# Four more column pairs by seven products, other fills for the attention, and a new beginning in a gated decoder layer

## What was changed

The two pairs of c_gate tiles, the pair of m_gate and the pair of m_q leave the direct stream and become four further pairs of the seven-product stage. Their results (with silu applied to the gates) are stored to a scratch in DRAM and read back when the attention wants them. The fill of the attention shrinks from 256 to 192 steps: the heads' q, k and v, then six tiles of branch A's last product, two to four steps per unit by a table. The memory attention takes the other A tiles, B and six tiles of C, eight steps per unit. What remains for the end is two C tiles and eight M tiles in place of eight C and eight M; the adds of M's tiles go from VectorE to GpSimd. The beginning takes x and W row block by row block, four accumulations side by side, with the matmuls ordered hi·hi, hi·lo, lo·hi, where it took one whole column tile after the other. The hardware loops over the pairs of heads are unrolled, and branch A's convolution is spread over more pairs.

```diff
     PAIRS = ([("a_v", 0), ("a_u", 0), ("a_v", 1), ("a_u", 1)]
              + [(name, i) for i in range(2) for name in ("b_c", "b_h", "b_gate", "b_b")]
+             + [("c_gate", 0), ("c_gate", 1), ("m_gate", 0), ("m_q", 0)]
              + [("g", i) for i in range(4 * DT // 2)] + [("a_gate", 0), ("a_gate", 1)])
+    SILU = ("c_gate", "m_gate")
...
+    KEPT = {"c_gate": 0, "m_gate": CT, "m_q": CT + MP}
...
     S_C = 3
-    S_M = S_C + 4 * CT
-    S_P = S_M + 1
+    S_P = S_C + 3 * (CT - 1)
     BR_A, BR_B, BR_C, BR_M = 0, 1, 2, 3
-    P_TILES = ([(BR_A, dt) for dt in range(DT)] + [(BR_B, dt) for dt in range(DT)] + [(BR_C, 0), (BR_C, 1)]
-               + [(BR_M, dt) for dt in range(DT)] + [(BR_C, dt) for dt in range(2, DT)])
+    P_TILES = [(br, dt) for br in (BR_A, BR_B, BR_C, BR_M) for dt in range(DT)]
     S_END = S_P + len(P_TILES)
     TILE = {S_P + n: bd for n, bd in enumerate(P_TILES)}
     S_OF = {bd: s for s, bd in TILE.items()}
...
+    S_M = S_P + 6
+    IN_M = 16
+    UNITS = 2 * NT
...
+    C_FILL = [(s, h, k) for s in range(S_C, S_M) for h in range(2) for k in range(tile_k(s))]
+    C_COUNT = ([3] * UNITS, [3] * UNITS, [4] * 10 + [2] * 4 + [3] * 2, [3, 3, 2] * 5 + [2])
+    FILL_AT, HALF_AT, SPLIT_AT, at = {}, {}, {0: [S_C + 1]}, 0
+    for g in range(UNITS * CT):
+        n = C_COUNT[g // UNITS][g % UNITS]
+        FILL_AT[g] = (at, at + n)
+        for s, h, k in C_FILL[at:at + n]:
+            if k == tile_k(s) - 1:
+                HALF_AT.setdefault(g + 1, []).append((s, h))
+                if h == 1:
+                    SPLIT_AT.setdefault(g + 1, []).append(s + 2)
...
-        count = (8, 8, 8, 8, 8, 8, 6, 6, 16, 16, 14, 14, 16, 16, 14, 14, 16, 16, 14, 14)[u - 4]
+        count = (8, 8, 8, 8, 8, 8, 6, 6, 11, 11, 11, 11, 16, 12, 12, 12, 12, 12, 12, 12, 12, 12, 12, 0)[u - 4]
...
-        M_FILL = [(S_M, h, k, KT) for h in range(2) for k in range(KT)]
-        M_FILL += [(s, h, k, CT) for s in range(S_P, S_P + IN_M) for h in range(2) for k in range(CT)]
+        M_FILL = [(s, h, k, CT) for s in range(S_M, S_M + IN_M) for h in range(2) for k in range(CT)]
...
+            for k in range(KH):
+                load_x11(k)
+                for u in range(2):
+                    sp.dma_start(w_pair[u][:, k, :], pair_src(u, k, k + 1, 0, 2 * P).rearrange("p k c -> p (k c)")
+                                 ).then_inc(s_x11[k], 16)
+            load_x21(0)
+            load_first(4)
+            load_x21(1)
+            for e in range(5, 8):
+                load_first(e)
...
+                if name in SILU or name == "m_q":
+                    if name in SILU:
+                        sp.wait_ge(s_sg, SG_NO[u])
+                    else:
+                        sp.wait_ge(s_sum, SUM_NO[u, 3])
+                    sp.wait_ge(s_xfree[u % 2], u // 2)
+                    n = KEPT[name] + 2 * i
+                    sp.dma_start(s_dram[n:n + 2, :, :].rearrange("n p t -> p n t"),
+                                 slot[u % 2][:, :, :]).then_inc(s_gst[u % 2], 16)
...
+            def load_sg(c):
+                sp.wait_ge(s_zpre, c)
+                sp.dma_start(sg[:, :], s_dram[c, :, :]).then_inc(s_sgl, 16)
...
-            for g in range(8):
-                u, n, h = g // 2 % 2, g % 2, g // 4
-                for k in range(KT):
-                    e = 4 * u + 2 * n + k // KH
-                    if h == 0 and k % KH == 0:
-                        pe.wait_ge(s_elo, e + 1)
-                    if g == 0 and k in (0, 2, KH):
-                        pe.wait_ge(s_xbl, k // 2 + 1)
-                    if g == 4 and k % KH == 0:
-                        pe.wait_ge(s_xbl, 4 + k // KH)
-                    w_h, w_l = first_w(e)
-                    nc.tensor.matmul(bank(g), w_h[:, k % KH, :], xT_hi[:, h, k, :], start=k == 0, stop=False)
-                    nc.tensor.matmul(bank(g), w_h[:, k % KH, :], xT_lo[:, h, k, :], start=False, stop=False)
-                    mm = nc.tensor.matmul(bank(g), w_l[:, k % KH, :], xT_hi[:, h, k, :], start=False, stop=k == KT - 1)
-                mm.then_inc(s_grp, 1)
+            for k in range(KH):
+                for part in range(3):
+                    for g in range(4):
+                        w, x = ((ring_hi, xT_hi), (ring_hi, xT_lo), (ring_lo, xT_hi))[part]
+                        if g == 0 and part < 2:
+                            pe.wait_ge((s_xbh, s_xbl)[part], k + 1)
+                        if g % 2 == 0 and part != 1:
+                            pe.wait_ge((s_ehi, s_elo)[part // 2], 2 * k + g // 2 + 1)
+                        nc.tensor.matmul(bank(g), w[:, g, k, :], x[:, 0, k, :], start=part == 0 and k == 0, stop=False)
+            def first_half(g, q):
+                h, e = g // 4, g % 4 + 4 * q
+                w_h, w_l = first_w(e)
+                for w, x, part in ((w_h, xT_hi, 0), (w_h, xT_lo, 1), (w_l, xT_hi, 2)):
+                    for k in range(KH):
+                        if h == 0 and k == 0 and part != 1:
+                            pe.wait_ge((s_ehi, s_elo)[part // 2], KH + e + 1)
+                        if g == 0 and part < 2 and k % 2 == 0:
+                            pe.wait_ge((s_xbh, s_xbl)[part], KH + k // 2 + 1)
+                        if g == 4 and k == 0 and part < 2:
+                            pe.wait_ge((s_xbh, s_xbl)[part], KH + 3 + q)
+                        mm = nc.tensor.matmul(bank(g), w[:, k, :], x[:, h, KH * q + k, :],
+                                              start=h == 1 and q == 0 and part == 0 and k == 0,
+                                              stop=q == 1 and part == 2 and k == KH - 1)
+                if q == 1:
+                    mm.then_inc(s_grp, 1)
+            for g in range(4):
+                first_half(g, 1)
+            for g in range(4, 8):
+                for q in range(2):
+                    first_half(g, q)
...
+            def fill(n0, n1):
+                for s, h, k in C_FILL[n0:n1]:
                     if k == 0:
-                        pe.wait_ge(s_pjfree, 2 * (s + d) + h - 1)
-                    k_steps(s + d, j + d, h, k, k + 1, h)
+                        pe.wait_ge(s_pjfree, 2 * s + h - 1)
+                    if s < S_P:
+                        k_steps(s, h, k, k + 1, h)
+                    else:
+                        p_steps(s, h, k, k + 1, h)
...
             def pair(c, last):
-                s = 4 * c
-                turn_v(c)
                 for u in range(UNITS):
-                    cut = 4 * u + (3 if u == 0 else 2)
-                    stream_part(s + S_C, S_C, 4 * u, cut)
+                    n0, n1 = FILL_AT[UNITS * c + u]
+                    part = (n0 + n1 + 1) // 2
+                    fill(n0, part)
+                    if u == 1:
+                        turn_v(c)
                     turn(c, u)
                     if u + 2 < UNITS or not last:
                         scores(c, u + 2)
-                    stream_part(s + S_C, S_C, cut, 4 * u + 4)
+                    fill(part, n1)
                     if u % 2 == 0 and u:
                         weigh(c, u // 2 - 1)
                 weigh(c, UNITS // 2 - 1)
...
-            with pe.Fori(0, CT - 1) as c:
-                pair(c, False)
-            pair(CT - 1, True)
+            for c in range(CT):
+                pair(c, c == CT - 1)
...
-            act.wait_ge(s_xr["11a"], 16)
-            x_hi(1, xT_hi[:, 0, 0:2, :], r11[:, 0:2, :])
-            first_hi_make(0)
-            act.wait_ge(s_xr["11b"], 16)
-            x_hi(2, xT_hi[:, 0, 2:4, :], r11[:, 2:4, :])
-            first_hi_make(1)
-            act.wait_ge(s_xr["21"], 16)
-            x_hi(3, xT_hi[:, 0, KH:KT, :], r21[:, :, :])
-            first_hi_make(2)
-            first_hi_make(3)
+            for k in range(KH):
+                act.wait_ge(s_x11[k], 48)
+                x_hi(k + 1, xT_hi[:, 0, k, :], r11[:, k, :])
+                for n in range(2 * k, 2 * k + 2):
+                    nc.scalar.activation(first_rows(n)[0], first_rows(n)[2], ACT.Copy).then_inc(s_ehi, 1)
+            for n in range(2):
+                act.wait_ge(s_x21[n], 16)
+                x_hi(KH + n + 1, xT_hi[:, 0, KH + 2 * n:KH + 2 * n + 2, :], r21[:, 2 * n:2 * n + 2, :])
+                first_hi_make(4 + n)
+            for e in range(6, 8):
+                first_hi_make(e)
...
+                    for s, h in HALF_AT.get(UNITS * c + k, ()):
+                        if s >= S_P:
+                            p_half(s, h, h)
...
+            def p_half(s, h, b):
+                br, dt = TILE[s]
+                home = gate_home[s]
+                gate = gate_at[home][:, hs(h)]
+                dve.wait_ge(s_pj, 2 * s + h + 1)
+                dve.wait_ge(s_gld[home], 16 * GATE_NO[s])
+                dst = merged[dt][:, hs(h)] if br == BR_A else gate
+                nc.vector.scalar_tensor_tensor(out=dst, in0=gate, scalar=1.0, in1=bank(b), op0=ALU.add,
+                                               op1=ALU.mult).then_inc(s_pjfree, 1)
...
```

(205 more changed lines are left out.)

602 lines of the change are left out of this document (261 added, 341 removed).

## The program it belongs to

```python
proj = x @ w_in[l]                      # x (1024, 1024), w_in (1024, 10248)
# split: a_glu 1024, a_gate 512, b_h b_b b_c b_gate 512 each, c_q c_k c_v 512 each,
#        c_f 8, c_gate 512, m_q 256, m_gate 256, g 4 x 1024
y_a = (silu(LN(conv31(a_u * sigmoid(a_v)) + b)) * silu(a_gate)) @ p_a[l]
y_b = (b_b * conv3(b_c * b_h) * silu(b_gate)) @ p_b[l]
y_c = (forgetting_attention(q, k, v, logf) * silu(c_gate)) @ p_c[l]   # 8 heads of 64, causal
y_m = (cross_attention(m_q, mk, mv) * silu(m_gate)) @ p_m[l]          # 4 heads, 256 memory rows
merged = sum(sigmoid(g[i]) * y[i] for i in range(4))
x = layer_norm(ALPHA * x + merged @ w_out[l])
```

## The kernel as it stood

| what | value |
|---|---|
| median of 3 runs (lowest to highest) | 1246.85 us (1243.31 to 1247.36) |
| the profiled execution, its span | 1247.81 us, 1246.0 us |
| busy: TensorE / VectorE / GpSimd / ScalarE | 1210.5 / 801.9 / 641.5 / 537.4 us |
| matmuls recorded | 5704 |
| TensorE's waits that the view of waits lists, longest | 8.1 us, the first matmul on GpSimd's low part of W |
| chain that ended last, TensorE's share | 84% |

### Profiler output for the unedited kernel

How to read it: one execution, slowest core, us unless ns; L and a number is a source line. 1 busy time by engine, 2 the same in 40 slices (tenths; PEclk the granted TensorE clock), 3 DMA queues, 4 the chain that set the end, 5 groups by cost and what they waited for, 6 DMA issues and landing times.

```text
span 1246.0 us, 16472 instructions
## 1 busy us (share of the span) xinstructions
PE 1210.5 (97%) x5704; PEld 1000.9 (80%) x5704; DVE 801.9 (64%) x1315; ACT 537.4 (43%) x984; POOL 641.5 (51%) x514
## 2 busy tenths in 40 slices
PE   6999999999999999999999999999999999999997
PEld 5888888888888888888788878778787888778886
DVE  5614765677566664347696666667666786876854
ACT  5233433344443443556344655646555444315000
POOL 6577887887777767877122322233322225547100
PEclk8999999999999999999999999999999999999999
DMA  7121231232332323335321111111002533367231
GB/s 238 35 68 35 68 102 34 68 126 100 113 105 99 135 102 102 120 101 177 112 63 57 34 34 50 34 50 49 19 18 85 173 124 118 102 219 258 72 135 68
DMA packets 92132, 118.49 MB, mean 95 GB/s; under 512 B 5912, under 2 KB 73496, under 8 KB 92064
## 3 DMA queue, kind: packets, MB, share of 16 engines
q1 hardware_dynamic: 92064, 117.60, 28.6%
HBM read 92.39 MB, written 25.20 MB: 94 GB/s over the span
## 4 chain that ended last, share of the span: by engine, by line
PE 84%; DVE 8%; issue 3%; ACT 2%; DMA 1%; POOL 1%; DVEq 0%; SPq 0%; ACTq 0%; POOLq 0%
PE pj L727 11%; PE pj L729 11%; PE pj L728 11%; PE pj L779 4%; PE pj L778 4%; PE pj L780 4%; PE pj L1030 3%; PE pt L729 3%; PE pt L727 3%; PE pt L728 3%; PE po L891 2%; PE pj L795 2%; PE pj L797 2%; PE pj L796 2%; PE pt L878 2%
## 5 line engine op out<-in xcount | busy, mean ns | idle before, releaser
L1527 POOL TENSOR_TENSOR ring_lo<-w_pair,ring_hi 128x512 fp32r<-128x512 f32 x168 | 232.1, 1384 | 116.2 <-ACT ring_hi L1086 116.1
L1576 POOL TENSOR_TENSOR w_lo<-w_raw,w_hi 128x128 fp32r<-128x128 f32 (+1 forms) x104 | 108.8, 1066 | 217.6 <-ACT w_hi L1176 215.5
L1719 DVE SCALAR_TENSOR_TENSOR po<-glu,cwa,po 128x512 f32<-128x512 f32 x232 | 159.4, 747 | 20.6 <-ACT po L1137 20.6
L1086 ACT ACTIVATE ring_hi<-w_pair 128x512 fp32r<-128x512 f32 x168 | 105.1, 628 | 155.0 <-PE pj L729 106.5
L727 PE MATMUL pj<-t_hi,ring_hi 128*128 128x512 f32 x392 | 152.9, 390 | 0.3 <-DVE slot L1683 0.3
L728 PE MATMUL pj<-t_lo,ring_hi 128*128 128x512 f32 x392 | 152.6, 389 | 0.0
L729 PE MATMUL pj<-t_hi,ring_lo 128*128 128x512 f32 x392 | 152.5, 389 | 0.0
L778 PE MATMUL pj<-xT_hi,w_hi 128*128 128x512 f32 x320 | 126.4, 395 | 0.0
L779 PE MATMUL pj<-xT_lo,w_hi 128*128 128x512 f32 x320 | 125.4, 392 | 0.0
L780 PE MATMUL pj<-xT_hi,w_lo 128*128 128x512 f32 x320 | 125.0, 391 | 0.0
L1683 DVE TENSOR_TENSOR slot<-pj,copy_p 128x512 f32<-128x512 f32 x56 | 38.5, 688 | 85.6 <-PE pj L729 85.4
(11 more groups left out here) (329 smaller groups left out, 2962.1 us busy)
## 6 DMA issues: line engine op xcount, KB each, us to landing
w_pair<-in_w_in SPq DMA_DIRECT2D x28, 1024.0 KB, 5.2
gate_scratch<-slot SPq DMA_DIRECT2D x16, 1024.0 KB, 4.0
gate<-gate_scratch SPq DMA_DIRECT2D x32, 512.0 KB, 3.6
w_raw<-in_w_in SPq DMA_DIRECT2D x20, 512.0 KB, 3.9
z_scratch<-slot SPq DMA_DIRECT2D x8, 512.0 KB, 2.6
bias<-cum_scratch SPq DMA_DIRECT2D x8, 512.0 KB, 3.6
wout_raw<-in_w_out SPq DMA_DIRECT2D x8, 512.0 KB, 5.8
x_tok<-in_x SPq DMA_DIRECT2D x8, 512.0 KB, 4.3
```

Source lines behind the costliest of these rows:

```text
L1086: nc.scalar.activation(ring_hi[:, j % RING, :, :], w_src(u, p), ACT.Copy).then_inc(s_rhi, 1)
L1527: nc.gpsimd.tensor_tensor(ring_lo[:, j % RING, :, :], w_src(u, p), ring_hi[:, j % RING, :, :], ALU.subtract).then_inc(s_rlo, 1)
L1576: nc.gpsimd.tensor_tensor(w_lo[:, j % 2, k, :], w_raw[:, j % 2, k, :], w_hi[:, j % 2, k, :], ALU.subtract).then_inc(s_wlo, 1)
L1719: nc.vector.scalar_tensor_tensor(out=acc if n < PAD_A else src, in0=src, scalar=cwa[:, ct, n:n + 1], in1=acc, op0=ALU.mult, op1=ALU.add).t ...
```

## A guess before measuring

The prediction took TensorE to bound the kernel nearly everywhere: 1246.9 us, less 10.9 for 48 fewer matmuls, less 7 at the beginning, plus 7 of waits on VectorE, gave 1236 us, range 1224 to 1248.

## Timing with the edit

Change in run time: +2.3%.

The changed kernel takes 1275.71 us (median of 6 runs, 1272.22 to 1278.79), the kernel before 1247.11 us in the same series: ratio 1.0233, 95% interval 1.0209 to 1.0256. It is 29 us slower, where 11 us faster was forecast.

What follows compares the result with a forecast made beforehand.

Steps and rivals of the forecast that it cites:

- the term for what comes back: Attention: part of the matmul time leaving the fill, about 43 us, returns as waits on VectorE, put at 7 us.
- VectorE's busy share: Attention: VectorE busy 209.6 of 308 us before; the same work in a stage some 15% shorter makes about 80%.
- the densest units: Attention stretches where VectorE was busy up to 10.1 of 12 us before; over 95% forecast after the change.
- the sum: Whole kernel: 1246.9 - 10.9 (fewer matmuls) - 7 (beginning) + 7 (waits on VectorE) = 1236 us.
- The end was counted as zero: End of the kernel: no gain or loss, put at zero, as were the unrolled loops.
- The distance of 0.226 us between matmuls: Seven-product stage: 884 matmuls in 200 us, so one costs 0.226 us; 48 fewer on the path are 10.9 us.
- the forecast 7 us: Beginning: start near 5 us, no second gap, some 2 to 3 us at the low clock; 7 us gained.
- The way to slower that was named: VectorE limits all 64 units, waits grow to 25 us, adds' order costs 2 more: 1256 us; slower had chance 0.10.

## Looking back

### Why the prediction was wrong

- **Main cause: the attention was not TensorE's to shorten.** The change takes 192 matmuls, 43.4 us, out of the fill of the attention (the products that TensorE works at between the steps of the softmax), and that stage became only 4.7 us shorter (299.9 to 295.2 us), while the column products ahead of it, with the four new pairs, grew by 73.6 us. Each query unit runs in a ring: TensorE transposes the probabilities and makes the next scores, ScalarE copies the high part and makes the exponential, VectorE adds the bias, normalises and subtracts for the low part, and only then may the next transpose overwrite its buffer. TensorE's wait for that low part rose from 4.8 to 23.5 us, and its idle time in the stage from 10.2 to 38.8. That thinning by itself does this was shown in the kernel before: with nothing changed but 192 matmuls of the fill left out, the attention fell by 12.7 us in place of 43.4 and the wait was 24.9 us (total 1233.0 us). With as many matmuls put back into the changed kernel the stage grew by 15.3 us. About a third of the fill was on the path. The unrolled loops and the new order are not the cause in the first two pairs of heads: with the matmuls put back these took 150.3 us, against 151.8 before the change.
- **VectorE's work stands in the ring.** With most of VectorE's subtractions for the low parts of q and k cut down in the changed kernel (20.6 us less work in the attention, the same matmuls), the total fell by 16 us, to 1259.6; in the kernel before, such a cut of 22.5 us gave 7 us.
- **The step that failed: the term for what comes back, put at 7 us.** The prediction scaled VectorE's busy share from 68% to some 80% and saw trouble only in the densest units. But VectorE is busy 49.3 of 71.7 us in the second pair and is still on the path, for it must wait inside the ring: in that pair 10.2 us for ScalarE's high part, 4.9 for the exponential, 3.0 for GpSimd's bias. These waits hardly shrink when fill goes: with the fill thinned alone in the kernel before they went from 8.8, 5.2 and 1.4 us to 6.4, 5.5 and 1.4, where the pair lost 10.9 us of matmuls. The mechanism, waits on VectorE in place of the removed fill, was right; what came back was 38.7 us, and thinning alone, in the kernel before, already brought back 30.7. The Trainium skill's page "Perfetto Trace Analysis", section "Identifying the Most-Contended Engine", says of VectorE, ScalarE and GpSimd to "use occupancy percentage". The trace does not agree for this stage: VectorE was 69% busy in that pair, and less work on it made the kernel faster.
- **The low clock, a cost that was not in the sum, but a small one.** In the attention TensorE was busy 256.4 us where 289.7 less 43.4 makes 246.3. About half of these 10 us come without a low clock: with the fill thinned in the kernel before TensorE was busy 251.2 us at a clock of 1.00. The rest goes with a granted clock of 0.94 to 0.98 in three of the four pairs, where the kernel before had 1.00 in all. What it cost in time is smaller still: in the run with the adds at the end cut down, the attention, which that edit does not touch, had a clock of 0.99 in place of 0.97 and took 293.0 us in place of 295.2. The lowest stretch, 0.72 from 916 to 928 us, holds a wait of 3.67 us for VectorE; after it the matmuls stand 0.43 us apart at a granted clock of 0.50, the 1.2 GHz level, until about 926 us, then 0.23 again. The Trainium skill's page "TensorE: Matmul & The Clock Gate", section "HAM oscillation", describes such falls after waits between bursts; the trace agrees at this place, with that wait.
- **The end was counted as zero and lost 12.7 us.** The memory attention and the last branch products shortened by 30.8 us in place of 43.5. In the last branch products the adds that moved to GpSimd held up its low parts of the weights: with these adds cut to 8 columns the stage took 36.3 us, against 40.5 to 42.2 in the runs that had them. Of the 5.9 us of the memory attention some 2 go with its clock of 0.96 (the stage took 119.2 us at 0.99 and 121.6 at 0.96); the rest was not taken apart.
- **What was right.** The distance of 0.226 us between matmuls held: 884 in 200 us again. The beginning gained the forecast 7 us (59.1 to 52.0 us to the first product), with a start at 5.76 us and no second gap, though the matmuls kept the distance of the low clock until about 12 us, some 6 us and not 2 to 3. The way to slower that was named, waits on VectorE in all units and an end that costs 2 us, is in kind the one that came: TensorE sat idle 38.8 us in the attention where that way had 25, the end lost 12.7 and not 2, and the time was 1275.7 us and not 1256. It had been given a chance of 0.10.
- **Open.** The third and fourth pair of heads lose 26.5 us of the 38.7. With the fill thinned nearly evenly in the kernel before (two or four matmuls per unit), the last two pairs lost 15.7, which leaves 10.8; with the matmuls put back into the changed kernel these pairs were 12.1 us longer than before the change. So some 11 us there come from something other than the mere loss of fill. Branch A's work on VectorE is part of it, 3 to 5 us: with its evacuations on ScalarE and its subtractions on GpSimd the fourth pair was 3.2 us shorter, and the third 2.0, which is no more than it varied in a run that left it unaltered (78.6 us in place of 80.8). How the rest divides between the uneven fill (two to four steps per unit) and the low clock was not tried.

### What to carry to other kernels

Matmuls that fill the gaps of another engine's ring are worth only the part of them that stands on the path, here a third; moving them to a place where they cost their full time can lose more than an algorithm with fewer matmuls saves. Before filler is moved, thin it alone and read what the stage gives back. An engine at 70% busy can be the bound when its waits for other engines lie inside the same ring.

### What the runs showed of the hardware

TensorE's clock fell more than once in the attention of the changed kernel. The timeline of TensorE where it was lowest:

```profile
920.65 0.48 PE L966 MATMUL pt<-ident,probs 128*128 128x128 f32 x1 [3.67 <-DVE pT_lo L2135]
...
922.42 0.63 PE L866 MATMUL pj<-xT_hi,w_hi 128*128 128x512 f32 x1
922.84 0.63 PE L867 MATMUL pj<-xT_lo,w_hi 128*128 128x512 f32 x1
...
928.79 0.39 PE L866 MATMUL pj<-xT_hi,w_hi 128*128 128x512 f32 x1
929.01 0.39 PE L867 MATMUL pj<-xT_lo,w_hi 128*128 128x512 f32 x1
```

The starts are 0.42 us apart after the wait and 0.22 us later on. The sum of idle time did not decide it: the kernel before with a quarter of this fill left out had 36.0 us of idle time in the same stage, in waits of at most 1.6 us each, and kept a clock of 1.00 throughout; the changed kernel, with 38.8 us, did not. Nor did the waits just ahead decide it alone: from 800 to 812 us the changed kernel's clock was 0.86 after waits of 0.62 and 1.18 us, and with the adds at the end cut down the same two waits stood at the same place and the pair kept 1.00.
